# A mixer and mixture-of-experts layer on one core: expert rows weighted at eviction and added into the residual in HBM, and a last stage that loads, normalises and stores

### Which function is being tuned?

```python
def expert_block(args):
    tok, wb, e = args
    xb = xt_pad[tok]
    gate, up = jnp.split(xb @ w_gu[e], 2, axis=-1)
    yb = (jax.nn.silu(gate) * up) @ w_down[e]
    return yb.astype(f32) * wb[:, None]

ys = lax.map(expert_block, (tok_buf.reshape(n_blocks, MOE_BLOCK),
                            w_buf.reshape(n_blocks, MOE_BLOCK), blk_exp))
y = jax.ops.segment_sum(ys.reshape(-1, D), tok_buf, num_segments=T + 1)[:T]
h = h + y
return rmsnorm(h, norm_final)
```

### What does the change do?

Each routing table entry is now a code of token and choice, from which come the row to gather (`source`), the row of the residual to add to (`target`, a spare tile for padding) and the index of the weight (`which`). The weights go to HBM. In the expert stage GpSimd gathers each block's rows and its 128 weights, the copy from PSUM multiplies by the weight, and an indirect DMA that adds puts the block of two gathers ago into `S["h1"]`. The two places of one token never stand in one block. `S["ys"]` and its zeroing are gone. The last stage holds all 16 tiles in SBUF.

```diff
@@ project_tokens, gpsimd
-                with pool.Fori(0, NT) as t:
-                    row = pool.snap((t * 2 + NE) * P)
-                    pool.wait_ge(unit, 3 * t + 12)
-                    pool.dma_start(S["ys"][bass.ds(row, 2 * P), :]...
-                pool.wait_ge(zeroed, 16 * NT)
+                pool.wait_ge(unit, 12)
+                pool.dma_start(S["h1"][NT], zero[:, :]).then_inc(zeroed, 16)
+                pool.wait_ge(zeroed, 16)
@@ project_out_and_route, sync and vector
+                sp.wait_ge(wt_ready, 1)
+                sp.dma_start(S["wt"].rearrange("(p n) o -> p (n o)", p=P), wt[:, :, :].rearrange("p t c -> p (t c)")).then_inc(wt_out, 16)
...
-                dve.tensor_copy(R["slots"][:, :], ps_c[:, 0:NBC])
+                code = R["which"]
+                dve.tensor_scalar(code[:, :], ps_c[:, 0:NBC], 1.0, 1.0, ALU.max, ALU.subtract)
+                dve.tensor_scalar(padf[:, :], ps_c[:, 0:NBC], 0.0, spare[:, 0:1], ALU.is_equal, ALU.mult)
+                dve.drain()
+                dve.tensor_scalar(high[:, :], code[:, :], 2 * NT - 2, 6, ALU.bitwise_and, ALU.logical_shift_left)
+                dve.tensor_scalar(low[:, :], code[:, :], 5, None, ALU.arith_shift_right)
+                dve.drain()
+                dve.tensor_tensor(R["source"][:, :], high[:, :], low[:, :], ALU.bitwise_or)
+                dve.drain()
+                dve.tensor_tensor(R["target"][:, :], R["source"][:, :], padf[:, :], ALU.add)
@@ experts, gpsimd
                 def gather(b):
...
-                    pool.wait_ge(xg_sem, 16 * b + 16)
+                def gather_weight(b):
+                    col = slice(b, b + 1) if isinstance(b, int) else bass.ds(b, 1)
+                    pool.tensor_tensor(pick[:, :], R["which"][:, col], none[:, :], ALU.add)
+                    pool.drain()
+                    pool.indirect_dma_start(picked[:, :], None, S["wt"], bass.IndirectOffsetOnAxis(ap=pick[:, 0:1], axis=0)
+                                            ).then_inc(wsl_sem, 16)
+
+                def scatter(b):
+                    pool.wait_ge(y_ready, b + 1)
+                    pool.tensor_tensor(to_tok[:, :], R["target"][:, bass.ds(b, 1)], none[:, :], ALU.add)
+                    pool.drain()
+                    pool.indirect_dma_start(acc, bass.IndirectOffsetOnAxis(ap=to_tok[:, 0:1], axis=0), ysb[:, :], None,
+                                            compute_op=ALU.add).then_inc(y_out, 16)
+
+                def keep_weight(b):
+                    pool.tensor_tensor(wsl[:, ...], picked[:, :], zero[:, :], ALU.add).then_inc(slot_ready, 1)
+                    pool.drain()
...
-                with pool.Fori(1, total + 1) as b:
-                    gather(b)
-                pool.wait_ge(y_out, total * 16 + 16)
+                with pool.Fori(2, total + 1) as b:
+                    pool.wait_ge(xg_sem, 16 * b)
+                    gather(b)
+                    scatter(pool.snap(b - 2))
+                    pool.wait_ge(wsl_sem, 16 * b)
+                    pool.wait_ge(y_out, 16 * b - 16)
+                    keep_weight(pool.snap(b - 1))
+                    gather_weight(b)
+                scatter(pool.snap(total - 1))
+                pool.wait_ge(y_out, total * 16)
@@ experts, scalar
                     act.wait_ge(down_done, b)
-                    act.wait_ge(y_out, 16 * b)
-                    act.activation(ysb[:, :], ps_y[:, :], ACT.Copy).then_inc(y_ready, 1)
+                    act.wait_ge(slot_ready, b)
+                    act.activation(ysb[:, :], ps_y[:, :], ACT.Copy, scale=wsl[:, bass.ds(slot, 1)]).then_inc(y_ready, 1)
-                def y_store(b, row):
-                    act.wait_ge(y_ready, b)
-                    act.dma_start(S["ys"][bass.ds(row, P), :], ysb[:, :]).then_inc(y_out, 16)
@@ combine (what is gone: gathers on gpsimd, two weighted additions and the squares on vector)
+            @block.sync
+                for t in range(NT):
+                    sp.dma_start(h[t][:, :], S["h1"][t]).then_inc(h_in[t], 16)
+                for t in range(NT):
+                    sp.wait_ge(o_ready, t + 1)
+                    sp.dma_start(out_v[t], h[t][:, :]).then_inc(o_out, 16)
+                sp.wait_ge(o_out, 16 * NT)
+            @block.scalar
+                for t in range(NT):
+                    col = slice(t, t + 1)
+                    act.wait_ge(h_in[t], 16)
+                    act.activation(sq[:, :], h[t][:, :], ACT.Square, accum_out=ssq[:, col])
+                    act.drain()
+                    act.activation(lnv[:, col], ssq[:, col], ACT.Ln, scale=1.0 / D, bias=K["eps"][:, :])
+                    act.drain()
+                    act.activation(rstd[:, col], lnv[:, col], ACT.Exp, scale=-0.5).then_inc(rstd_ready, 1)
+            @block.vector
+                for t in range(NT):
+                    dve.wait_ge(rstd_ready, t + 1)
+                    dve.scalar_tensor_tensor(out=h[t][:, :], in0=h[t][:, :], scalar=rstd[:, t:t + 1], in1=nf[:, :],
+                                             op0=ALU.mult, op1=ALU.mult).then_inc(o_ready, 1)
```

More of the change, by code:

```diff
@@ L49 @@
 NBLK = 2 * T // P + NE
-YB = NBLK + NT
 EPS = 1e-6
@@ L179, in _ @@
                 pool.wait_ge(zero_made, 1)
-                with pool.Fori(0, NT) as t:
-                    row = pool.snap((t * 2 + NE) * P)
-                    pool.wait_ge(unit, 3 * t + 12)
-                    pool.dma_start(S["ys"][bass.ds(row, 2 * P), :].rearrange("(n p) d -> p n d", p=P),
-                                   zero[:, :].rearrange("p (o d) -> p o d", o=1).to_broadcast((P, 2, D))
-                                   ).then_inc(zeroed, 16)
-                pool.wait_ge(zeroed, 16 * NT)
+                pool.wait_ge(unit, 12)
+                pool.dma_start(S["h1"][NT], zero[:, :]).then_inc(zeroed, 16)
+                pool.wait_ge(zeroed, 16)
             @block.sync
@@ L1239, in project_out_and_route @@
         iota = sb("iota", [P, P])
-        tokf = sb("tokf", [P, NT, 2])
+        codef = sb("codef", [P, NT, 2])
+        spare = sb("spare", [P, 1])
+        padf = sb("padf", [P, NBC])
+        high = sb("high", [P, NBC], I32)
+        low = sb("low", [P, NBC], I32)
+        wt = sb("wt", [P, NT, 2])
+        posi = sb("posi", [P, 2 * NT], I32)
         blki = sb("blki", [P, 2 * NT], I32)
@@ L1271, in project_out_and_route @@
         h1_out, xt_out = [sem("rt_h1_out0"), sem("rt_h1_out1")], [sem("rt_xt_out0"), sem("rt_xt_out1")]
+        wt_ready, wt_out = sem("rt_wt"), sem("rt_wt_out")
         counted, ranked, hot_ready, table_done = sem("rt_counted"), sem("rt_ranked"), sem("rt_hot"), sem("rt_table")
@@ L1288, in _ @@
                           allow_small_or_imprecise_dtypes=True).then_inc(made, 1)
-                pool.iota(tokf[:, :, :], [[P, NT], [0, 2]], base=0, channel_multiplier=1,
+                pool.iota(codef[:, :, :], [[2, NT], [1, 2]], base=1, channel_multiplier=2 * NT,
+                          allow_small_or_imprecise_dtypes=True).then_inc(made, 1)
+                pool.iota(spare[:, :], [[0, 1]], base=T, channel_multiplier=1,
                           allow_small_or_imprecise_dtypes=True).then_inc(made, 1)
@@ L1320, in _ @@
                     load_expert_slice(sp, w_gu, w_down, slice(0, 1), i, w_stage).then_inc(w_next, 16)
+                sp.wait_ge(wt_ready, 1)
+                sp.dma_start(S["wt"].rearrange("(p n) o -> p (n o)", p=P), wt[:, :, :].rearrange("p t c -> p (t c)")).then_inc(wt_out, 16)
                 sp.wait_ge(w_next, 16 * (KC + DE // P))
+                sp.wait_ge(wt_out, 16)
             @block.tensor
@@ L1459, in _ @@
                 lo(1, 1)
-                dve.wait_ge(made, 3)
+                dve.wait_ge(made, 4)
                 dve.wait_ge(par, 80)
@@ L1589, in _ @@
                 dve.drain()
-                dve.tensor_copy(R["pos"][:, :], posf[:, :])
+                dve.tensor_copy(posi[:, :], posf[:, :])
                 dve.drain()
-                dve.tensor_scalar(blki[:, :], R["pos"][:, :], 7, None, ALU.arith_shift_right)
+                dve.tensor_scalar(blki[:, :], posi[:, :], 7, None, ALU.arith_shift_right)
                 dve.drain()
@@ L1611, in _ @@
                     dve.tensor_tensor(blk_hot[:, c, :], blk_hot[:, c, :].bitcast(F32),
-                                      spread(tokf[:, :, :].rearrange("p t c -> p (t c)"), NBC), ALU.mult
+                                      spread(codef[:, :, :].rearrange("p t c -> p (t c)"), NBC), ALU.mult
                                       ).then_inc(hot_ready, 1)
@@ L1620, in _, with experts @@
                 dve.drain()
-                dve.reciprocal(R["wt"][:, :, 0], den[:, :])
+                dve.reciprocal(wt[:, :, 0], den[:, :])
                 dve.drain()
-                dve.tensor_tensor(R["wt"][:, :, 1], R["wt"][:, :, 0], e2[:, :], ALU.mult)
+                dve.tensor_tensor(wt[:, :, 1], wt[:, :, 0], e2[:, :], ALU.mult).then_inc(wt_ready, 1)
                 dve.wait_ge(table_done, 1)
```

(127 more changed lines are left out.)

### What did one profiled run look like?

How to read it: one execution, slowest core, us unless ns; L and a number is a source line. 1 busy time by engine, 2 the same in 40 slices (tenths; PEclk the granted TensorE clock), 3 DMA queues, 4 the chain that set the end, 5 groups by cost and what they waited for, 6 DMA issues and landing times. The chain is left out here.

```text
span 2244.4 us, 33607 instructions
## 1 busy us (share of the span) xinstructions
PE 1930.4 (86%) x10314; PEld 1624.8 (72%) x10315; DVE 1285.8 (57%) x2064; ACT 1028.9 (46%) x1882; POOL 247.4 (11%) x234
## 2 busy tenths in 40 slices
PE   5999999489999688869998599999999999999700
PEld 4888888367777577758886487888888788888600
DVE  5232322376766588853333688756466866664677
ACT  5333333364555345432222277655455756654500
POOL 0000000100000133400000011101101111111153
PEclk9999999799999799979998599999999999999955
DMA  6344442542342478754435289957757977776587
GB/s 216 113 150 164 148 156 103 125 124 90 108 121 82 143 274 270 267 200 150 136 138 202 102 327 368 363 202 291 266 198 281 370 286 281 288 284 263 211 282 273
DMA packets 204454, 472.04 MB, mean 210 GB/s; under 512 B 29489, under 2 KB 91521, under 8 KB 204417
## 3 DMA queue, kind: packets, MB, share of 16 engines
q1 hardware_dynamic: 176016, 367.26, 46.7%
q0 software_dynamic: 17312, 63.97, 8.3%
q10 hardware_dynamic: 11088, 40.38, 4.4%
HBM read 349.17 MB, written 122.37 MB: 210 GB/s over the span
## 5 line engine op out<-in xcount | busy, mean ns | idle before, releaser
L1872 DVE TENSOR_TENSOR we_lo<-w_stage,we_hi 128x1024 fp32r<-128x1024 f32 (+1 forms) x416 | 451.1, 1135 | 51.9 <-ACT we_hi L1807 46.6
L1807 ACT ACTIVATE we_hi<-w_stage 128x1024 fp32r<-128x1024 f32 (+1 forms) x416 | 378.1, 992 | 54.0 <-DMA w_stage<-in_w_gu_dram 53.8
L68 PE MATMUL ps_u<-wt_hi,xT_hi 128*128 128x512 f32 x512 | 202.4, 395 | 9.2 <-DVE wt_lo L318 9.2
L68 PE MATMUL pe_u<-we_hi,xe_hi 128*128 128x256 f32 x720 | 203.1, 282 | 4.1 <-DVE we_lo L1872 4.1
L68 PE MATMUL pc_u<-xc_hi,wc_hi 128*128 128x512 f32 (+1 forms) x416 | 168.1, 404 | 44.0 <-DVE wc_lo L720 38.8
L69 PE MATMUL ps_u<-wt_lo,xT_hi 128*128 128x512 f32 x512 | 200.8, 392 | 0.0
L70 PE MATMUL ps_u<-wt_hi,xT_lo 128*128 128x512 f32 x512 | 200.6, 392 | 0.0
L69 PE MATMUL pe_u<-we_lo,xe_hi 128*128 128x256 f32 x720 | 199.2, 277 | 0.0
L70 PE MATMUL pe_u<-we_hi,xe_lo 128*128 128x256 f32 x720 | 199.1, 277 | 0.0
L70 PE MATMUL pc_u<-xc_hi,wc_lo 128*128 128x512 f32 (+1 forms) x416 | 165.4, 398 | 0.0
L69 PE MATMUL pc_u<-xc_lo,wc_hi 128*128 128x512 f32 (+1 forms) x416 | 165.0, 397 | 0.0
(11 more groups left out here) (291 smaller groups left out, 3839.6 us busy)
## 6 DMA issues: line engine op xcount, KB each, us to landing
w_stage<-in_w_gu_dram SPq DMA_DIRECT2D x256, 512.0 KB, 9.0
w_stage<-in_w_down_dram SPq DMA_DIRECT2D x128, 512.0 KB, 11.7
s_ys<-ysb ACTq DMA_DIRECT2D x45, 512.0 KB
s_ys<-zero_y POOLq DMA_DIRECT2D x16, 1024.0 KB, 5.3
s_kR<-res SPq DMA_DIRECT2D x40, 256.0 KB, 2.3
r_kr<-s_kR SPq DMA_DIRECT2D x16, 640.0 KB, 6.9
s_val<-val SPq DMA_DIRECT2D x16, 514.0 KB, 3.8
r_val<-s_val SPq DMA_DIRECT2D x16, 514.0 KB, 7.7
```

The lines of the kernel that those rows point to most:

```text
L68: pe.matmul(out, ah, bh, start=first, stop=False)
L1807: act.activation(w_hi[:, k, c], w_stage[:, k, c], ACT.Copy).then_inc(w_hid, 1)
L1872: dve.tensor_tensor(w_lo[:, k, c], w_stage[:, k, c], w_hi[:, k, c].bitcast(F32), ALU.subtract).then_inc(w_split, 1)
```

### How long did it take before?

| | before |
|---|---|
| time, median of 3 | 2248.39 us (2239.19 to 2250.05) |
| the profiled execution: time, span | 2246.3 us, 2244.4 us |
| TensorE busy | 1930.4 us (86%) |
| VectorE busy | 1285.8 us (57%) |
| ScalarE busy | 1028.9 us (46%) |
| GpSimd busy | 247.4 us (11%) |
| DMA moved | 472.04 MB, mean 210 GB/s |
| HBM read, written | 349.17 MB, 122.37 MB |
| expert stage | about 1270 to 2125 us of the span |
| last stage | 2125 to 2244 us of the span |

### What was expected?

The prediction took TensorE to bound the expert stage, with TensorE idle in the last stage. It summed 2248 - 67 + 7 + 40 = 2228 us, took 2222 because the stall shrinks itself, and gave a range of 2178 to 2300.

### What happened to the run time?

Run time went up by 4.6%.

| | before | after |
|---|---|---|
| time, median | 2246.06 us (4 runs) | 2345.86 us (2341.01 to 2358.18, 4 runs) |
| span of the profiled execution | 2244.4 us | 2339.3 us |
| first to last row gather, 45 blocks | 1266.3 to 2098.0 us: 18.5 a block | 1262.2 to 2270.5 us: 22.4 a block |
| last stage | 119 us | 44 us |

The kernel became slower: 1.0456 of before, interval [1.0403, 1.0509]. From the first to the last row gather the expert stage grew from 831.7 to 1008.3 us, by 177 us; the last stage shrank by 75 us.

The account below looks back on a forecast made before the run.

Parts of the forecast that it names:

- The last stage: Final 16 tiles: without two gathered rows and two VectorE passes each, about 52 us instead of 119, a gain of about 67.
- The landing of the last scatter: Between expert stage and last stage: the last scatter must land before the last stage starts, about 5 us added.
- the routing: Routing before the expert stage: a few small VectorE operations and a store, 2 us added.
- the zeroing: First stage: the zeroing that the change removes was off the path, so 0 us gained.
- The chain of GpSimd: Expert stage: POOL's ordered work from copy to next gather's landing, 20 to 26 us against 21.9; stall 0 to 4 us.
- The 40 us put down for the expert stage: Expert stage: stalls in about 32 blocks plus the accumulate's reads of its target, 40 us together.
- The size of an adding scatter: Expert stage: scatter landing 8 to 10 us with DMA full; reading 0.5 MB of target costs about 1.3 us.
- The strongest way to the other side: Expert stage: adding scatter lands in 12 us or more, 32 blocks wait 5 us each; 2348 us at worst, about 2290 with half.

### Why was the prediction wrong?

The main cause of the slowdown: in the new GpSimd loop the drain behind each index operation waits until the indirect DMA issued just before it has landed. That puts the row gather, the adding scatter and the weight gather of a block one behind the other, and a block takes 22.4 us where it took 18.5. With the drains replaced by waits on the index operations' own semaphores, and one small operation more each, the kernel took 2187.8 us, against 2345.9 as changed and 2246.1 before. With that done for the scatter's index alone it took 2235.6 us (one run).

**The last stage: right.** A gain of 67 us was forecast from 16.8 MB at the speeds seen; it is 75 (119 to 44 us), because DMA moved them at 382 GB/s, where the 48 us of the estimate are 350 and 4 us stood beside them for a first landing and the tail. ScalarE was forecast at 1.0 us a tile for the squares; with the logarithm and the exponential it was 1.67, and it hid behind DMA all the same: it was through with the 16 tiles at 2326 us, and DMA was busy for 0.96 of the stage to 2339.

**The landing of the last scatter, the routing, the zeroing: small, but not as forecast.** The prediction added 7 us for the first two and took nothing off for the third. The first row gather comes 4 us earlier than before, and the stretch from the last gather to the last stage takes 25 us against 27: 6 us less in all. No run shows which part gave them.

**The chain of GpSimd: the step that failed.** The prediction added up what GpSimd does between a block's copy and the next gather's landing (scatter index, scatter landing, kept weight, weight gather, next index, gather landing) to 20 to 26 us. TensorE left it 21.9, so the stall was put at 0 to 4 us in 32 blocks. Behind each index operation stood the 0.86 us of pause that the old loop showed: the scatter was to start when its index is ready, and the weight gather to cost its issue. In fact the scatter has to wait for the landing of the row gather ahead of it, and the next row gather for that of the 512 bytes of weights. The groups of GpSimd with the change show it:

```profile
L1766 POOL DMA_INDIRECT s_h<-ysb,idx_to x45 | 73.6, 1636 | 231.8 <-issue 231.8
...
L1771 POOL TENSOR_TENSOR w_slot<-w_picked,w_zero 128x1 f32 x44 | 48.9, 1111 | 278.9 <-DMA s_h<-ysb,idx_to 278.9
L1752 POOL DMA_INDIRECT xg<-s_xt,idx_from x43 | 46.3, 1078 | 119.9 <-issue 113.7 <-ACT ysb L1884 6.2
```

Per block there are 5.2 us of pause before the scatter and 2.6 before the row gather; 0.86 of each had been counted. That is 6.1 us a block unseen. The loop then adds up, all of it from the trace: 1.1 + 5.2 + 0.3 for the gather's issue, the drain and the scatter's index, 1.2 for the copy, 1.6 + 6.3 for the scatter's issue and the rest of its landing, 1.1 for the kept weight, 2.6 for the weight gather's index, pauses and issue, 0.4 + 2.6 for the next index and drain: 22.4 us, which is the measured time of a block. The 40 us put down for the expert stage were 177 us. TensorE lost 138 us of it in 30 waits for rows (one of 10.06 us ended at 1904.93, the landing of the gather issued at 1897.89); most of the rest goes with its clock, which was granted at 0.90 to 0.97 in the windows from 1400 us on, where it had been 1.00: its busy time rose from 1930 to 1966 us for as many matmuls. Behind that wait of 10 us a matmul of 128x512 took 0.63 us until 1909.3, and 0.39 after.

**The size of an adding scatter: about right, and not the cause by itself.** 8 to 10 us of landing were forecast; it was 7.8 in the mean with the drains (one with no other queue on the DMA engines took 6.0 us, one beside weight loads 10.4), and 8.7 without them. With a scatter that stores and doesn't add, and the drains kept, the kernel took 2247.5 us: 98 us less. A block took 1.9 us less, and the scatter itself landed in 6.2 us in the mean, 1.6 less. With the drains replaced TensorE didn't wait for gathered rows behind the first block, though the scatter added. So the DMA time of the scatter mattered, but through the row; a scatter that stores, with the drains replaced as well, wasn't run. An adding DMA had to be GpSimd's anyway: by the Trainium skill, "DMA: Bandwidth & Descriptors", section "SWDGE vs HWDGE vs iDMA", accumulation per element during a DMA is had from GpSimd's software queue only. No run here tries another engine; in the traces the adding scatters are in the software queue, q0.

**The strongest way to the other side** was 2348 us with a stall of 5 us in each of 32 blocks. The time came to 2346, and TensorE's 30 waits were 4.6 us in the mean; but the reason given was a scatter that lands in 12 us or more, and none did: the longest took 11.7, the mean 7.8. That the number was met is luck, since the mechanism was another; the prediction itself gave 2222 us.

### What carries over to other kernels?

An instruction that is free while its engine has nothing on its way can become a wait once DMAs of that engine overlap: before the change the pause at such a drain was 0.86 us; with three DMAs in the loop it was 5.2 and 2.6. When work is added to an engine's loop, list each drain and each wait with what is in flight at that point, and order a producer and its consumer with the producer's own semaphore; the kernel with such waits was 158 us faster than the one with drains. By the Trainium skill, "GPSIMD Engine Reference", section "2.1 Instruction dispatch", such a wait on the producer's completion semaphore belongs between a GpSimd instruction and a next one that reads partitions which another of the engine's cores wrote; no run here shows what happens without it. A pause with the releaser "issue" in front of a DMA is worth comparing with landings: here the pause before the scatter ended 0.80 to 1.05 us after one in 44 of 45 blocks. Where times to landing fall into two groups, compare means or whole spreads: by the medians the scatter that only stores (7.0 us) was slower than the adding one (6.5), by the means it was faster (6.2 against 7.8).

### What did the runs show of the hardware?

- A drain on GpSimd held the next indirect DMA until the one before had landed. Gathers with no drain between them were issued 1.24 us apart in the last stage before the change, while the first took 4.2 us to land and the second 5.2, so it isn't the queue that holds them. Whether the engine or something else behind the drain does the waiting isn't settled by these runs. The gathers before the change, from GpSimd's timeline:

```profile
2125.89 0.94 POOL L1930 DMA_INDIRECT f_y<-s_ys,pos  x1 [26.52 <-PEq L1922]
2127.14 0.94 POOL L1930 DMA_INDIRECT f_y<-s_ys,pos  x1 [0.30 <-issue]
2128.38 0.94 POOL L1930 DMA_INDIRECT f_y<-s_ys,pos  x1 [0.30 <-issue]
2129.62 0.93 POOL L1930 DMA_INDIRECT f_y<-s_ys,pos  x1 [0.30 <-issue]
```

- An adding scatter of 512 KB: 1.64 us of instruction and 7.8 us from issue to landing (mean; 5.9 to 11.7), against 1.22 and 6.2 (3.3 to 9.5) for a plain one, both with the drains. The short ones (24 and 20 of 45) took 5.9 to 6.6 us with adding and 3.3 to 3.7 without. Traffic of the software queue cost 19.5% of the DMA engines for 45 MB with adding and 13.2% for 46 MB without.
- A gather of 128 elements of 4 bytes landed in 3.0 us (median; 2.3 to 6.2), nearly half of the 7.0 of a gather of 512 KB in the same kernel.
- TensorE's granted clock fell from 1.00 to between 0.90 and 0.97 in stretches with pauses of some microseconds in most blocks (30 waits for rows in 45 blocks), and was 1.00 again from 1400 to 2000 us with the drains replaced.
